# Decode attention: requesting one cache's pages from ScalarE's instruction stream

### What does this kernel compute?

```python
kv_a = new_a if past is None else jnp.concatenate([past[0].astype(new_a.dtype), new_a], axis=1)
...
oa = diff_attention(qa, kv_a[:, :, 0].reshape(B, L, H_A, 2, DQ_A), kv_a[:, :, 1], q_pos, jnp.arange(L), lam)
...
kv_b = jnp.concatenate([past[1].astype(new_b.dtype), new_b], axis=1)
...
o_cs = nsa_compressed_selected(qb_, kv_b, q_pos, b_cmp_w, b_qk_g[1])
```

### Which lines change?

The function that loaded a group is split in two. The sync engine still reads the page numbers and requests the first cache's loads behind its wait. The second cache's loads from the fifth group on are requested by ScalarE: behind its copy of the value sums of a group's step it reads the four page numbers of the group that takes this buffer next, and requests four loads. The first four groups stay with the sync engine. The number of loads, their sizes and their buffers are the same.

```diff
-def load_group(nc, d, k, sp, m, a, b, wait=None):
-
-    _, pages = nc.values_load_multi_w_load_instructions(
-        k.page_rows[0:1, 4 * m:4 * m + 4], engines=[mybir.EngineType.SP],
-        min_val=0, max_val=d.cache_b.shape[0] - 1)
+def page_ids(nc, d, k, engine, m):
+
+    return nc.values_load_multi_w_load_instructions(
+        k.page_rows[0:1, 4 * m:4 * m + 4], engines=[engine],
+        min_val=0, max_val=d.cache_b.shape[0] - 1)[1]
+
+
+def load_a(nc, d, k, sp, m, a, wait=None):
+
+    pages = page_ids(nc, d, k, mybir.EngineType.SP, m)
     if wait is not None:
         sp.wait_ge(*wait)
     for i in range(4):
         sp.dma_start(a[:, i, :], d.cache_a[bass.ds(pages[i], 1), :, :]
                      .rearrange("a p n -> p (a n)")).then_inc(k.a_loaded[m % RING], 16)
+
+
+def load_b(nc, d, k, eng, engine, m, b, wait=None):
+
+    pages = page_ids(nc, d, k, engine, m)
+    if wait is not None:
+        eng.wait_ge(*wait)
     for i in range(4):
-        sp.dma_start(b[:, i, :], d.cache_b[bass.ds(pages[i], 1), :, 256:512]
-                     .rearrange("a p n -> p (a n)")).then_inc(k.b_loaded[m % RING], 16)
+        eng.dma_start(b[:, i, :], d.cache_b[bass.ds(pages[i], 1), :, 256:512]
+                      .rearrange("a p n -> p (a n)")).then_inc(k.b_loaded[m % RING], 16)
...
-                        load_group(nc, d, k, sp, m, pa[m % RING], pb[m % RING], (summed, old) if old else None)
+                        load_a(nc, d, k, sp, m, pa[m % RING], (summed, page_step[m - RING] + 1) if m >= RING else None)
+                        if m < RING:
+                            load_b(nc, d, k, sp, mybir.EngineType.SP, m, pb[m])
...
                     if 3 <= n < N + 3:
                         copy_o(n - 3)
+                    if n - 3 in page_step and page_step.index(n - 3) + RING < DB * NG:
+                        m = page_step.index(n - 3) + RING
+                        load_b(nc, d, k, act, mybir.EngineType.Activation, m, pb[m % RING])
                     if n == N + 1:
                         out.square_c(act, 0, 3, 6, sa)
                     copy_turn(n, 0)
```

More of the change, by code:

```diff
@@ L1148, in _ @@
                 for m in range(EARLY):
-                    load_group(nc, d, k, sp, m, k.early_a[m], k.early_b[m])
+                    load_a(nc, d, k, sp, m, k.early_a[m])
+                    load_b(nc, d, k, sp, mybir.EngineType.SP, m, k.early_b[m])
                 for c in range(NSEC):
@@ L1640, in decode_attend @@
     a_of = {n: a for a, n in enumerate(a_steps)}
+    page_step = [n for n in range(N) if steps[n][1] == "page"]
     tp_order = []
@@ L1719, in _ @@
                             continue
-                        old = next((x + 1 for x in range(N) if steps[x][1] == "page"
-                                    and steps[x][0] * NG + steps[x][2] == m - RING), None)
-                        load_group(nc, d, k, sp, m, pa[m % RING], pb[m % RING], (summed, old) if old else None)
+                        load_a(nc, d, k, sp, m, pa[m % RING], (summed, page_step[m - RING] + 1) if m >= RING else None)
+                        if m < RING:
+                            load_b(nc, d, k, sp, mybir.EngineType.SP, m, pb[m])
                     elif what == "win":
```

### What did one profiled run look like?

The page is one execution under the profiler, slowest core; times in us unless marked ns, Lnnn a source line. Parts: engine busy times, 40 slices in busy tenths (PEclk is TensorE's granted clock), DMA queues, the critical chain, the costliest instruction groups (busy, mean ns, idle before and its releaser), DMA issues. The chain is left out here.

```text
span 1778.6 us, 39060 instructions
## 1 busy us (share of the span) xinstructions
PE 1623.3 (91%) x14840; PEld 1257.1 (71%) x14840; DVE 788.8 (44%) x1554; ACT 612.8 (34%) x1410; POOL 138.5 (8%) x219
## 2 busy tenths in 40 slices
PE   7999999998899889998996788889989889789998
PEld 6888888877678767776765566666666667567776
DVE  5222121254138444344335345665666565773321
ACT  4311121242013313312204345555555555642210
POOL 3000000044100010000003000000000000110010
PEclk9999999999899999998998799999999999899999
DMA  7565565586633234337235679899889879763455
GB/s 232 158 193 190 176 199 146 195 287 220 213 113 107 72 109 132 113 107 207 89 95 208 245 283 379 322 346 357 331 320 364 298 279 358 265 219 105 158 177 168
DMA packets 219160, 379.58 MB, mean 213 GB/s; under 512 B 42301, under 2 KB 122206, under 8 KB 218174
## 3 DMA queue, kind: packets, MB, share of 16 engines
q1 hardware_dynamic: 210462, 350.38, 58.1%
q0 software_dynamic: 7520, 24.09, 4.0%
q10 hardware_dynamic: 992, 2.62, 0.4%
HBM read 344.47 MB, written 40.71 MB: 217 GB/s over the span
## 5 line engine op out<-in xcount | busy, mean ns | idle before, releaser
L372 PE MATMUL pj_ps<-pj_whi,pj_xhi 128*128 128x512 f32 (+1 forms) x1024 | 415.1, 405 | 7.8 <-PEq L95 6.0
L373 PE MATMUL pj_ps<-pj_wlo,pj_xhi 128*128 128x512 f32 (+1 forms) x1024 | 400.3, 391 | 0.0
L374 PE MATMUL pj_ps<-pj_whi,pj_xlo 128*128 128x512 f32 (+1 forms) x1024 | 399.0, 390 | 0.0
L297 DVE TENSOR_TENSOR pj_wlo<-pj_w,pj_whi 128x1024 fp32r<-128x1024 f32 (+1 forms) x128 | 156.9, 1227 | 443.2 <-ACT pj_whi L255 442.0
L255 ACT ACTIVATE pj_whi<-pj_w 128x1024 fp32r<-128x1024 f32 (+1 forms) x128 | 132.2, 1033 | 502.9 <-DMA pj_w<-in_w_in 502.9
L372 PEld LDWEIGHTS pj_ps<-pj_whi,pj_xhi 128*128 128x128 f32 x1024 | 196.3, 192 | 67.7 <-issue 31.6
L374 PEld LDWEIGHTS pj_ps<-pj_whi,pj_xlo 128*128 128x128 f32 x1024 | 196.5, 192 | 40.2
L373 PEld LDWEIGHTS pj_ps<-pj_wlo,pj_xhi 128*128 128x128 f32 x1024 | 196.8, 192 | 33.8
L1904 ACT ACTIVATE fr_kT<-da_tp 128x512 f32<-128x512 f32 x200 | 119.5, 597 | 164.0 <-PE da_tp L1778 161.1
L2014 DVE COPY fr_kT<-da_tp 128x512 f32<-128x512 f32 x128 | 88.4, 691 | 83.0 <-PE da_tp L1778 82.9
L1778 PE MATMUL da_tp<-all_ident,fr_front 128*128 128x128 f32 x640 | 95.5, 288 | 22.0 <-DMA fr_front<-in_cache_a_kv 12.2
(11 more groups left out here) (566 smaller groups left out, 2159.9 us busy)
## 6 DMA issues: line engine op xcount, KB each, us to landing
fr_front<-in_cache_a_kv SPq DMA_DIRECT2D x128, 512.0 KB, 6.3
da_pa<-in_cache_a_kv SPq DMA_DIRECT2D x128, 512.0 KB, 6.0
pj_w<-in_w_in SPq DMA_DIRECT2D x119, 512.0 KB, 4.6
px_pages<-in_cache_b_kv SPq DMA_DIRECT2D x256, 128.0 KB, 2.4
fr_front<-in_cache_b_kv SPq DMA_DIRECT2D x128, 128.0 KB, 6.6
da_pb<-in_cache_b_kv SPq DMA_DIRECT2D x128, 128.0 KB, 6.1
proj<-pj_out SPq DMA_DIRECT2D x52, 256.0 KB, 5.3
fr_kT<-in_w_out SPq DMA_DIRECT2D x16, 512.0 KB, 4.8
```

The lines of the kernel that those rows point to most:

```text
L297: dve.tensor_tensor(self.wlo[:, r, :, 0:n], self.w[:, r, :, 0:n], self.whi[:, r, :, 0:n], ALU.subtract).then_inc(self.wlo_ready, 1)
L372: pe.matmul(acc, hi, high, start=kc == 0, stop=False)
L373: pe.matmul(acc, hi, low, start=False, stop=False)
L374: last = pe.matmul(acc, lo, high, start=False, stop=kc == KC - 1)
```

### How fast was the old version?

| | us |
|---|---|
| median of 3 runs | 1792.59 (1791.8 to 1804.48) |
| profiled execution, its own time | 1781.35 |
| its span | 1778.6 |
| TensorE busy in the span | 1623.3 (91%) |
| ScalarE busy in the span | 612.8 (34%) |
| from 1250 to 1300 us: TensorE busy | 46.13 |
| from 1250 to 1300 us: VectorE busy | 30.19 |
| from 1250 to 1300 us: ScalarE busy | 28.19 |

### What was expected?

TensorE, nearest the limit in decode, would wait for ScalarE's later key copy: 60 us over sixty groups, less at most 12.2 us of page waits, more for steps with less other work; taken as +55 us, 1848 us (1812 to 1890).

### Faster or slower?

The edit cost 8.0% of the run time.

The kernel with the change took 1927.86 us (median of 4 runs, 1926.63 to 1939.24) against 1794.09 us of the kernel before beside it. The ratio of the runs is 1.0802, with a 95% interval of 1.0759 to 1.0846; the two medians alone give 133.8 us and 1.0746, so half a per cent between two ratios says little here. The profiled execution has a span of 1924.9 us, 146.3 us more than that of before (a quick execution, 1781.35 us), and nearly all of that lies in the decode stage: its key transposes ran from 996.2 to 1526.3 us before and run from 993.6 to 1671.3 us now.

The account below looks back on a forecast made before the run.

Parts of the forecast that it names:

- ScalarE as the place of the loss: Decode stage: second-cache requests and page reading add some 3.9 us to ScalarE's ordered stream; page waits return at most 12.2 us.
- The length of the block: ScalarE between value copy and next key copy: reading and requests take some 3.9 us, moving the key copy near 1256.4.
- A step loses 1 us: TensorE's transposes of the probabilities move from 1256.05 to about 1257.1, awaiting the key copy's bank; sixty groups make 60 us.
- ScalarE's work alone, 8.1 us against 7.5: Decode step: ScalarE's 4.2 us plus 3.9 us added exceeds TensorE's 7.5 us step, already costing 0.6 us.
- The way to the other side: Requests and overlapped reading fit into 1.9 us, TensorE never waits for ScalarE, 12.2 us of page waits go: about 1781 us.

### Why was the prediction right in direction and too small in size?

**The cause.** The change puts 3.2 us of reading and requesting between two copies of ScalarE's ordered stream, where 1.25 us had been idle in the step shown before the change; the key copy behind it comes 2.1 us later in each group, TensorE waits for the bank that this copy frees, and its granted clock falls in stretches. With no request moved, but five unused copies of 3.27 us on ScalarE at the same place, the kernel took 1914.45 us, 1.069 times the kernel before, against 1.0802 for the change. So the second queue and later loads are not needed for the loss; at most some 20 us are left for them. The trace says the same: followed back from the last product ahead of 1640 us to 1040 us, from each instruction to what released it, this chain in the kernel after spends 91.6 us in ScalarE's requests and 32.1 us in its reading, and 16.5 us in first-cache loads. In the kernel before, where ScalarE requests and reads nothing, it was 52.8 us in the loads, from 1500 back to 1040 us.

**ScalarE as the place of the loss: right.** The prediction said that the change would be paid in ScalarE's stream, and not by the loads. TensorE's wait for first-cache pages even fell, from 12.2 to 7.6 us. The Trainium skill ("DMA: Bandwidth & Descriptors", section "Issuing engines are not separate DMA queues") says that requests from several engines run on the same 16 DMA engines, and that issuing from more of them saves only the sequencer's time to initiate. The traces agree as far as they show it: the second cache's loads landed no sooner, in 6.6 and 6.1 us before and in 6.9 and 6.5 us after (medians for the two kinds of buffer). The time that the sync engine saved bought nothing: its wait for free buffers ahead of the loads grew from 128.9 to 417.9 us.

**The length of the block: right.** 3.9 us were forecast from the start of the value copy to that of the key copy (1252.48 to 1256.4). It was 3.63 us in the step shown and 3.62 us on average.

**"A step loses 1 us": wrong, and this is the term that failed.** The prediction took a step in which TensorE had other work between the key transposes and the transposes of the probabilities, 1256.05 - 1254.71 = 1.34 us past the end of the key copy (1.45 us to the first product), let this hide that much of a delay of 2.3 us, and multiplied the rest by all 60 groups. It said that steps with less other work lose more, but gave that no number. The guest's work is not spread evenly. Read group by group from the timeline before, the time from the end of ScalarE's latest key copy to the transposes of the probabilities was at most 0.2 us in 29 of 64 groups, and 0.44 us in the median. The timeline of the kernel before shows such a step two groups beyond the one used:

```profile
1269.48 0.60 ACT L1904 ACTIVATE fr_kT<-da_tp 128x512 f32<-128x512 f32 x1 [2.29 <-PE da_tp L1778]
...
1270.22 0.63 PE L1817 MATMUL da_tp<-all_ident,da_e 128*128 128x128 f32 x4
```

The copy ends at 1270.08 and the transposes start 0.14 us later: nothing is hidden. That alone is not the whole miss. With each group's own delay less its own hidden time, the prediction's rule gives 1.4 us a group, 84 us in all. What a group hides at one wait comes back at another, at least in part: TensorE's waits for the key copy ahead of the next key transposes grew from 9.4 to 18.9 us, and ahead of the probabilities of the new rows from 1.2 to 14.8 us. In the end a delay of 2.1 us cost 146.3 / 60 = 2.4 us a group in span; how the part above 1.4 us divides among later waits and the clock was not measured apart. The other runs, in which ScalarE did other extra work at the same place, follow the same line. In the table, lateness is how much longer than before the next key copy starts behind the start of the value copy, in the mean, and the loss is the ratio's excess times the 1786 us of before, over 60 groups (from the medians it is 0.14, 1.03, 2.15, 2.23 and 2.06):

| what ScalarE did extra in each group | lateness over before, us | loss per group, us | granted clock of the stage |
|---|---|---|---|
| read the page numbers | 0.15 | 0.10 | 0.99 |
| four requests | 0.94 | 0.99 | 0.96 |
| five unused copies in a block | 1.89 | 2.05 | 0.93 |
| read and request (the change) | 2.09 | 2.39 | 0.90 |
| the change, with six unused products of TensorE in each group | 2.15 | 2.10 | 0.99 |

**The clock: not in the sum at all.** The prediction priced the wait as idle time only. The granted clock of the stage fell from a mean of 1.00, the 2.4 GHz level but for one short stretch near 1196 us, to 0.90, with many stretches at 1.2 GHz. In the kernel after, the score products that take 1.04 us at the full clock took 1.93 us at 1293.79, after waits for ScalarE of 2.13 and 0.48 us:

```profile
1285.86 1.04 PE L1806 MATMUL da_sa<-fr_kT,at_qa 128*32 128x512 f32 x8
...
1290.39 1.14 PE L1792 MATMUL da_tp<-all_ident,da_pa 128*128 128x128 f32 x8 [2.13 <-ACT fr_kT L1918]
1292.02 1.08 PE L1792 MATMUL da_tp<-all_ident,da_pb 128*128 128x128 f32 x4 [0.48 <-ACT fr_kT L1918]
...
1293.79 1.93 PE L1806 MATMUL da_sa<-fr_kT,at_qa 128*32 128x512 f32 x8
```

TensorE's busy time for the same 14840 products grew by 51 us, but with its waits filled by unused products the clock was 0.99 again and the kernel took 1909.05 us, 10 us less than the change by the medians against before and 18 us less by the ratios. So the clock was worth some 10 to 18 us beyond what those products cost, and the delay of ScalarE's stream is most of the rest. The Trainium skill ("TensorE: Matmul & The Clock Gate", section "HAM oscillation — how this bites in real kernels") tells of waits between groups of products that send the clock down, with the next group starting slow. Its waits are for loads and here they are for ScalarE; otherwise this trace agrees, by the waits of 2.13 and 0.48 us and the 1.93 us behind them.

**"ScalarE's work alone, 8.1 us against 7.5": not what bounds it.** The sum adds the 3.9 us in full, though the reading runs beside the value copy. In the kernel after, ScalarE's 251.3 us of busy time and the 169.4 us of reading and requesting ahead of key copies make 421 us in a window of 600 us, so the sum leaves room. And five unused copies spread over five places of ScalarE's step cost 1.59 per cent, about 0.5 us a group, against 2.05 us in one block.

**The way to the other side: closed by half of its condition.** To come out faster, requests and reading would have had to fit into 1.9 us. The four requests alone take 2.1 us in the median, the reading 1.2 us, and they follow one another, so that the key copy starts 3.62 us behind the start of the value copy.

### What carries over to other kernels?

Before work is moved to an engine that looks idle, find the idle time at the very place in its ordered stream, and the length of the block that goes there: here 0.8 us of reading behind the value copy, where 1.25 us were idle in about half of the groups, cost 0.1 us a group, and each microsecond by which the next copy came later cost about a microsecond in every group. When a delay is to be hidden behind another engine's work, read that work over all steps of the loop, not in one. Requests and register work are not counted as busy time, so an engine that shows 54% busy (249 of 460 us here) can have no room for them; the sync engine, which here mostly waits for free buffers, was the cheaper place for a request.

### What did the runs show of the hardware?

A request costs the engine that makes it about as much on ScalarE as on the sync engine: 344 ns in the median against 333 ns. With its register instructions four of them take 2.1 us in the median on either engine, and on ScalarE the next copy does not start meanwhile although its data is there (3.24 us of idle time without a wait at 1305.60). The copy ahead does not hold a request or a read back: with the numbers read once ahead of the stage, the first request was out at 1260.93, 0.07 us after the start of the value copy at 1260.86; in the change the reading began at 1301.98, 0.01 us after the value copy.

Products that nobody uses raised the granted clock of the stage from 0.90 to 0.99 and made the kernel 10 to 18 us faster, although they took 93.0 us of TensorE's time.
